# The second layer's output projection as fourteen half-size products

## What was changed

Layer 1's output projection takes the form that layer 0's has: two halves of the inner width (heads 0 to 3, heads 4 to 7), each as seven half-size products, 28 products of twelve matmuls in all. `ODD_ORDER` gives the order of the steps; the sums of y blocks are made by DVE (`odd_less`), the sums of weight blocks by adding DMAs of POOL (`out_sum_4` to `out_sum_7`). `hi7` and `out_high` on ACT, `lo7` and `out_low` on DVE split weights and y blocks. The pieces of the last two heads move to earlier products: the tiles of head 7 from the products 5 and 6 to 2 and 3, its transposes from product 10 to 7. The tail after it takes layer 0's order. Of the two functions `odd_out` below, the one with `hi7` runs on ACT, the one with `lo7` on DVE. The lists for layer 0 and the renaming are left out.

```diff
+ODD_LEFTS = ((0, 1), (0, 2), (0, 5), (0, 6), (1, 1), (0, 4), (0, 7), (0, 3), (1, 2), (1, 5), (1, 6), (1, 3),
+             (1, 7), (1, 4))
+ODD_SUMS = ((0, 5), (0, 6), (0, 3), (0, 7), (1, 5), (1, 6), (1, 3), (1, 7))
+ODD_PLACES = {0: ((0, 1), (0, 3)), 1: ((0, 2), (1, 5), (1, 4)), 2: ((0, 5), (1, 3)), 3: ((0, 6), (1, 6)),
+              4: ((1, 1), (1, 2), (1, 7)), 5: ((0, 4),), 6: ((0, 7),)}
+LEFTS_OF = (OUT_LEFTS, ODD_LEFTS)
+SUMS_OF = (OUT_SUMS, ODD_SUMS)
+PLACES_OF = (OUT_PLACES, ODD_PLACES)
+PLACE_OF = [{what: place for place, users in places.items() for what in users} for places in PLACES_OF]
+BEFORE_IN_PLACE = [{users[n]: users[n - 1] for users in places.values() for n in range(1, len(users))}
+                   for places in PLACES_OF]
...
 STEPS += [(u, p) for u in range(LEAD, UNITS) for p in order(u)]
+ODD_STEP = len(STEPS)
+STEPS += [(OUT_OF[1] + h, p) for h, p in ODD_ORDER]
+END = len(STEPS)
...
@@ -789,13 +791,21 @@
                 head_root(2 * j - 2)
                 head_root(2 * j - 1)
             late_sums(8 + 2 * j)
+        out_sum_5(1, 0)
+        out_sum_5(1, 1)
         head_root(6)
+        out_sum_6(1, 0)
         head_root(7)
+        out_sum_4(1, 0)
+        out_sum_6(1, 1)
+        out_sum_7(1, 1)
+        out_sum_4(1, 1)
+        out_sum_7(1, 0)
         post(1, 0)
         post(1, 1)
-        post(1, 2)
         pre(8)
         pre(9)
+        post(1, 2)
         post(1, 3)
         pre(10)
         pre(11)
...
         def odd_out():
-            s, n = S_OUT[1], N_OUT[1]
-            for q in range(4):
-                odd_tail(q)
-                hi(s + q + 2)
-            p_high(1)
-            for t in range(TILES):
-                act.wait_ge(product_ready, n + t + 1)
-                c = 40 + 2 * t
-                square_any(bank[t][:, :], sums[:, c:c + 1], post_sum)
-            for q in range(4, 7):
-                hi(s + q + 2)
-
-            def y_square(t):
-                act.wait_ge(product_ready, n + 4 + t + 1)
-                c = 41 + 2 * t
-                square_any(bank[4 + t][:, :], sums[:, c:c + 1], post_sum)
-
-            y_square(0)
-            y_square(1)
-            ple_norm(1, 0)
...
+            num_copy(6, 2, 6)
+            num_copy(6, 3, 7)
+            scale_rows(7, 4)
+            hi7(ODD_STEP + 2)
+            exponents(7)
+            out_high(1, 0, 7)
+            hi7(ODD_STEP + 3)
+            out_high(1, 0, 3)
+            num_copy(7, 0, LAST_NUM[0])
+            out_b_copy(1, 0)
+            out_b_copy(1, 1)
+            for n in range(1, TILES):
+                num_copy(7, n, LAST_NUM[n])
+            hi7(ODD_STEP + 4)
+            y_copy(6, 0, LAST_Y[0])
+            y_copy(6, 1, LAST_Y[1])
+            hi7(ODD_STEP + 5)
+            y_copy(7, 0, LAST_Y[0])
+            y_copy(7, 1, LAST_Y[1])
+            out_high(1, 1, 2)
+            hi7(ODD_STEP + 6)
+            out_high(1, 1, 5)
+            out_high(1, 1, 6)
+            hi7(ODD_STEP + 7)
+            out_s5_copy(1, 0)
+            out_high(1, 1, 3)
+            out_s5_copy(1, 1)
+            hi7(ODD_STEP + 8)
+            out_high(1, 1, 7)
...
@@ -1754,11 +1734,25 @@
                                      b_tok[:, g:g + 1], gu[:, :, (g % 4) * P:(g % 4 + 1) * P], ALU.add,
                                      ALU.mult).then_inc(yb_ready, 1)
 
+        def odd_less(h, p):
+
+            dve.wait_ge(out_sum, out_sum_count(1, h, p) - 1)
+            x1, x2, y1, y2 = [out_raw(1, h, q) for q in (1, 7, 2, 4)]
+            if p == 5:
+                dve.wait_ge(y32_odd, 8 * h + 8)
+                dve.tensor_tensor(x2, x2, y2, ALU.subtract).then_inc(out_sum, 1)
+            if p == 6:
+                dve.tensor_tensor(x1, x2, x1, ALU.subtract).then_inc(out_sum, 1)
+            if p == 3:
+                dve.tensor_tensor(y1, x1, y1, ALU.add).then_inc(out_sum, 1)
+            if p == 7:
+                dve.scalar_tensor_tensor(x2, x1, -1.0, y2, ALU.mult, ALU.subtract).then_inc(out_sum, 1)
...
         def odd_out():
-            s = S_OUT[1]
-            for q in range(4):
-                odd_tail(q)
-                lo(s + q + 2)
-                if q == 1:
-                    head_scale(7)
-            p_low(1)
-            for q in range(4, 7):
...
-            x_low(7, 3)
+            for tp in range(2):
+                z_gate(3, 2 + tp)
+                o_gate(3, 2 + tp)
+            head_norm(6)
+            scaled_args(7, 4)
+            make_state(7, 0, 5)
+            make_state(7, 1, 7)
+            probs(7, 6)
+            lo7(ODD_STEP + 2)
+            make_state(7, 2, 5)
+            head_scale(6)
+            out_low(1, 0, 7)
+            lo7(ODD_STEP + 3)
+            out_low(1, 0, 3)
+            head_norm(7)
+            lo7(ODD_STEP + 4)
+            head_scale(7)
+            lo7(ODD_STEP + 5)
+            out_low(1, 1, 2)
+            odd_less(1, 5)
+            lo7(ODD_STEP + 6)
+            out_low(1, 1, 5)
+            odd_less(1, 6)
+            lo7(ODD_STEP + 7)
+            out_low(1, 1, 6)
+            odd_less(1, 3)
+            odd_less(1, 7)
+            lo7(ODD_STEP + 8)
+            out_low(1, 1, 3)
+            out_low(1, 1, 7)
+            out_c_make(1, 0)
 
         def tail(l):
...
@@ -2265,10 +2251,7 @@
                     make_state(x, 0, 7)
                 if k == 6:
                     s5_make(u, 1)
-                if step_of(u, k) + 2 < len(STEPS):
-                    lo7(step_of(u, k) + 2)
-                else:
-                    lo(S_OUT[1] + k - 5)
+                lo7(step_of(u, k) + 2)
                 if k == 0 and j:
                     head_scale(x - 1)
                 if j == 0 and k == 1:
@@ -2297,9 +2280,23 @@
                     if u not in LAST:
                         s6_add(u + 1)
                     one_head(x + 1)
-                if u == LAST[1] and k >= 1:
-                    y_low(2 * k - 2)
-                    y_low(2 * k - 1)
+                if u == LAST[1]:
+                    if k == 1:
+                        out_low(1, 0, 1)
+                    if k == 2:
+                        odd_less(0, 5)
+                        out_low(1, 0, 2)
+                    if k == 3:
+                        out_low(1, 0, 5)
+                        odd_less(0, 6)
+                    if k == 4:
+                        out_low(1, 0, 6)
+                        odd_less(0, 3)
+                    if k == 5:
+                        out_low(1, 1, 1)
+                        odd_less(0, 7)
+                    if k == 6:
+                        out_low(1, 0, 4)
 
         odd_oz(0)
         for j in range(1, 4):
...
-        def out_product(h, p, tp):
-
-            g = STEP[OUT + h, p]
+        def out_product(l, h, p, tp):
+
+            g = STEP[OUT_OF[l] + h, p]
             r = ring(g)
-            place = OUT_PLACE[h, p]
+            place = PLACE_OF[l][h, p]
             if tp == 0:
-                pe.wait_ge(y_ready, out_left_count(h, p))
+                pe.wait_ge(y_ready, out_left_count(l, h, p))
             if h == 0:
                 if p == 1:
...
-                if p == 5:
+                    pe.wait_ge(a_free, 2 * LAST[l] + tp + 1)
+                if p == 5 and l:
+                    pe.wait_ge(num_used, 4 * 7 + 2 * tp + 1)
+                elif p == 5:
                     pe.wait_ge(y32_b, 8)
                 if p in (2, 6):
-                    pe.wait_ge(out_b_copied, tp + 1)
+                    pe.wait_ge(out_b_copied, 2 * l + tp + 1)
...
-        def odd_out():
-            l = 1
-            s = S_OUT[1]
-            for nb in range(2):
-                for q in range(4):
-                    if nb == 0 and q < 3:
-                        pe.wait_ge(y_ready, len(OUT_LEFTS) + 4 * q + 4)
-                    elif nb == 0:
-                        pe.wait_ge(y_ready, len(OUT_LEFTS) + 16)
-                    sl = s + 4 * nb + q
-                    u = LAST[l]
-                    for t in range(TILES):
-                        if q == 0 and nb == 0:
-                            pe.wait_ge(a_free if t < 2 else b_free, 2 * u + t % 2 + 1)
-                        if q == 0 and nb == 1 and t < 2:
-                            pe.wait_ge(c_free, 2 * u + t + 1)
-                        if q == 0 and nb == 1:
-                            pe.wait_ge(y32_odd, 16)
-                        done = token_tile(sl, t, 4 * nb + t, None, 4 * q, 4, q == 0, q == 3)
-                        if q == 3:
-                            done.then_inc(product_ready, 1)
-                        if nb == 0:
-                            odd_end(4 * q + t)
-                    if q < 3:
-                        done.then_inc(half_used, 1)
-
         def tail(l):
-            if l:
-                odd_out()
             s = S_PLE[l]
 
...
@@ -2848,33 +2805,33 @@
                 pe.wait_ge(c_free, 2 * LAST[1] + 1)
                 row_of_head(7, 4)
             if i == 1:
+                pe.wait_ge(num_used, 4 * 6 + 3)
```

(217 more changed lines are left out.)

442 lines of the change are left out of this document (138 added, 304 removed).

## The computation

```python
# D_MODEL 1024, SEQ 512, two layers; layer 0: conv_gmlp_mixer, layer 1: mlstm_mixer
for i in range(DEPTH):
    xn = rmsnorm(h, pre_g[i])
    y = mixer_i(xn, ...)                      # ends in  y (512 x 2048) @ w_out (2048 x 1024)
    h = h + rmsnorm(y, post_g[i])
    gate = sigmoid(rmsnorm(h, ple_g[i]) @ w_ple_gate[i])
    h = h + gate * (p[i] @ w_ple[i])

# layer 1, mlstm_mixer, 8 heads of 256 columns; its last lines:
hc = moveaxis(hc, 2, 3).reshape(bsz, seq, 2048)
y = hc * sigmoid(o) * silu(z)
return y @ w_out
```

## The kernel as it stood

| | before |
|---|---|
| median of 3 runs | 975.31 us (975.27 to 977.23) |
| the profiled execution's own time | 976.82 us |
| its span in the trace | 975.1 us |
| busy PE / DVE / ACT / POOL | 963.0 / 670.6 / 524.8 / 101.7 us |
| PE instructions | 4470 |
| chain of work that ended last | PE 95%, DVE 2%, DMA 1% |
| longest waits of PE | 2.5 us for a DMA at the start, 2.4 us in layer 0's output projection, 2.0 us between the layers |

### Its profile

How to read it: one execution, slowest core, us unless ns; L and a number is a source line. 1 busy time by engine, 2 the same in 40 slices (tenths; PEclk the granted TensorE clock), 3 DMA queues, 4 the chain that set the end, 5 groups by cost and what they waited for, 6 DMA issues and landing times.

```text
span 975.1 us, 12032 instructions
## 1 busy us (share of the span) xinstructions
PE 963.0 (99%) x4470; PEld 796.6 (82%) x4470; DVE 670.6 (69%) x885; ACT 524.8 (54%) x839; POOL 101.7 (10%) x136
## 2 busy tenths in 40 slices
PE   8999999999999999999999999999999999999998
PEld 7888888888877887887887888888888888888887
DVE  6767787786879677749796756775576676421835
ACT  6444554555455575636565656556563775441732
POOL 2020100101000013104010101010101000000500
PEclk9999999999999999999999999999999999999999
DMA  9665947749486974745956647382938163242122
GB/s 337 203 156 146 260 152 192 182 133 285 117 233 187 264 174 159 230 117 132 321 146 178 162 141 186 117 227 90 248 128 214 23 173 129 87 172 87 44 87 87
DMA packets 26268, 163.50 MB, mean 168 GB/s; under 512 B 3297, under 2 KB 3681, under 8 KB 8418
## 3 DMA queue, kind: packets, MB, share of 16 engines
q1 hardware_dynamic: 18722, 108.20, 29.1%
q0 software_dynamic: 7488, 54.53, 28.8%
HBM read 158.53 MB, written 4.19 MB: 167 GB/s over the span
## 4 chain that ended last, share of the span: by engine, by line
PE 95%; DVE 2%; DMA 1%; issue 1%; ACT 1%; POOL 0%; DVEq 0%; ACTq 0%
PE bank L2424 18%; PE bank L2427 18%; PE bank L2426 17%; PE bank L2330 6%; PE bank L2331 6%; PE bank L2332 6%; PE bank L2457 3%; PE bank L2460 3%; PE bank L2459 3%; PE bank L2481 1%; PE bank L2482 1%; PE bank L2483 1%; PE bank L2741 1%; DMA raw<-in_slots 1%; PE bank L2745 1%; PE bank L2723 1%
## 5 line engine op out<-in xcount | busy, mean ns | idle before, releaser
L1575 DVE TENSOR_TENSOR w_lo<-raw,w_hi 128x1024 fp32r<-128x1024 f32 x230 | 271.4, 1221 | 155.2 <-ACT w_hi L876 150.4
L2424 PE MATMUL bank<-w_hi,l_hi 128*128 128x512 f32 x784 | 317.1, 404 | 0.0
L2427 PE MATMUL bank<-w_hi,l_lo 128*128 128x512 f32 x784 | 306.4, 391 | 0.0
L2426 PE MATMUL bank<-w_lo,l_hi 128*128 128x512 f32 x784 | 306.0, 390 | 0.0
L876 ACT ACTIVATE w_hi<-raw 128x1024 fp32r<-128x1024 f32 x230 | 230.8, 1055 | 110.4 <-DMA raw<-in_slots 60.0
L2424 PEld LDWEIGHTS bank<-w_hi,l_hi 128*128 128x128 f32 x784 | 147.7, 188 | 32.2 <-DVE s L1693 1.7
L2427 PEld LDWEIGHTS bank<-w_hi,l_lo 128*128 128x128 f32 x784 | 147.5, 188 | 31.5
L2426 PEld LDWEIGHTS bank<-w_lo,l_hi 128*128 128x128 f32 x784 | 147.8, 189 | 30.5 <-issue 1.0
L702 POOL DMA_DIRECT2D raw<-in_slots x44 | 39.1, 970 | 463.8 <-DVE w_lo L1575 438.0
L1540 DVE TENSOR_TENSOR w_lo<-raw,w_hi 128x1024 fp32r<-128x1024 f32 x36 | 42.4, 1220 | 55.9 <-ACT w_hi L813 55.9
L813 ACT ACTIVATE w_hi<-raw 128x1024 fp32r<-128x1024 f32 x36 | 36.2, 1058 | 65.3 <-PE bank L2332 62.8
(11 more groups left out here) (263 smaller groups left out, 1339.8 us busy)
## 6 DMA issues: line engine op xcount, KB each, us to landing
raw<-in_slots SPq DMA_DIRECT2D x87, 1024.0 KB, 6.8
raw<-in_slots POOLq DMA_DIRECT2D x52, 1024.0 KB, 9.0
h<-in_x SPq DMA_DIRECT2D x8, 512.0 KB, 7.2
out<-h SPq DMA_DIRECT2D x4, 512.0 KB, 7.8
h<-out SPq DMA_DIRECT2D x4, 512.0 KB, 7.8
out<-h SPq DMA_DIRECT2D x7, 256.0 KB, 2.0
raw<-in_slots SPq DMA_DIRECT2D x2, 512.0 KB, 6.0
g_post<-in_g_rows SPq DMA_DIRECT2D x2, 512.0 KB, 8.3
```

Source lines behind the costliest of these rows:

```text
L1575: dve.tensor_tensor(w7_lo[:, ring(g), c], raw7[:, source(*STEPS[g]), c], w7_hi[:, ring(g), c].bitcast(F32), ALU.subtract).then_inc(w7_lo_r ...
L2424: pe.matmul(dst[:, :], left_hi, w7_hi[:, r, c], start=(first and k == 0), stop=False, skip_group_check=True)
L2426: pe.matmul(dst[:, :], left_hi, w7_lo[:, r, c], start=False, stop=False, skip_group_check=True)
L2427: done = pe.matmul(dst[:, :], left_lo, w7_hi[:, r, c], start=False, stop=(k == 3), skip_group_check=True)
```

## Forecast, written ahead of the run

TensorE was taken to set the time in layer 1's output projection: 975.3 us before, minus 10.4 for saved matmuls, plus 3 for new waits, gave 968 us (968.0 predicted), between 964.3 and 973.5.

## On the chip

Slower: a run takes 0.53% more time than it did.

The kernel became slower: 980.43 us (median of 8 runs, 977.74 to 983.6) against 975.51 us before (8 runs beside them), a ratio of 1.0053 with a 95% interval of 1.004 to 1.0065. The profiled execution took 979.87 us with a span of 978.1 us.

What follows compares the result with a forecast made beforehand.

Steps and rivals of the forecast that it cites:

- 48 matmuls go, 10.2 to 10.7 us: In layer 1's output projection, 32 products of twelve matmuls become 28, taking 10.2 to 10.7 us off TensorE.
- VectorE has hardly slack: In layer 1's output projection, VectorE gains some 31 us; it needs 4.9 us per 24-matmul step, TensorE 5.1.
- 2 to 4 us of new waits: New TensorE waits, 2 to 4 us, at the last heads' earlier work and in the steps with sums.
- The other side: Fuller VectorE and queued adding DMAs make TensorE wait about 1 us in most steps, 14 in all: 979 us; slower 0.09.
- The tail keeps its length: The tail after layer 1's output projection was claimed to take as long as before.

## Review

### Why the prediction was wrong

**The main cause.** The kernel became slower because TensorE waited for two weight sums. The projection is done in two halves, each as seven half-size products; ScalarE and VectorE split every weight block in a high and a low part before TensorE uses it. Product 6 of each half needs product 5's weight block with another added to it, by a DMA of GpSimd into the same buffer. That DMA can start only after VectorE has split the old block, and the new order put product 6 directly behind product 5. From the end of that split TensorE had 11.7 us of other work in the first half and 10.3 in the second. The first sum arrived 12.5 us after its issue and had to be split behind that. The second arrived after 7.9 us, and with its split and that of a y block behind it on VectorE the chain took 13.0. With both sums left out and all else kept, the kernel took 968.75 us and not 980.43. With nothing left out, and only one other step put between products 5 and 6, which gave TensorE over 17 us of work in between, it took 968.89 us. Some 11.5 us, more than the whole gain, hung on that order.

**"48 matmuls go, 10.2 to 10.7 us": right.** Back-to-back matmuls start 0.227 us apart, which makes it 10.9 us. With the order mended, the stage took 89.4 us against 96.8 before.

**"VectorE has hardly slack": not what made the kernel slower.** The forecast priced VectorE's added work at 31 us, and its busy time rose by 31.1 (670.6 to 701.7). But it counted only work. In the 14 us with the worst hole VectorE was busy for 9.70, and in front of its split of the first sum it stood idle for 12.00 us. The two runs at about 969 us left it all its added work, so that work isn't the cause of the loss. It may be behind what they still wait for: 2.0 and 2.2 us, in a stretch in which VectorE is busy for 12.31 and 12.54 of 14 us.

**"2 to 4 us of new waits": the step that failed.** It was 12.6 us in three waits (6.6, 2.7, 3.3), and 3.0 us more at half clock behind two of them. With 15.6 for the forecast's 3 and 10.9 for the gain, its sum gives 975.5 - 10.9 + 15.6 = 980.2 us, and 980.43 was measured. The forecast never set the adding DMA's latency against the time between the split that frees its buffer and the product that uses it. The two orders, each as (half, product), show the difference. Layer 0 goes ... (0, 5), (1, 2), (1, 5), (0, 6), (1, 6) ..., with two steps between products 5 and 6 of the first half and one in the second. The new order goes ... (0, 5), (0, 6), (1, 2), (1, 5), (1, 6) ..., with none in either. With one step put between them, the stage took 89.4 us. That is 3.5 more than 85.9, which is its 96.8 us before less the 10.9 of saved matmuls. So the new waits are there within the forecast's 2 to 4, and the 968.89 us of that run are near its 968: its other terms held.

**The other side, "about 1 us in most steps, 979 us": a good number by luck.** It named a full VectorE and adding DMAs queued behind the work that finishes the last two heads. The waits were not spread, VectorE was not full where the longest lay, and the late sums waited for a split, not for such work on GpSimd: the idle time before both issues ended with VectorE's split.

**What lengthened the first sum.** The 2 MB of h, to which the layer's output is added, were loaded at the same moment (issued at 832.48 us, the sum at 832.88). With h loaded later, the sum came after 7.9 us and the kernel took 975.67 us, 4.8 less. The Trainium skill, DMA: Bandwidth & Descriptors, section SWDGE vs HWDGE vs iDMA, says that DMAs from GpSimd and from the other engines feed different queues of the same 16 engines, which take turns; the traces agree, with 12.5 us beside h and 7.9 without. The second sum came in 7.9 us, with no h beside it, and still made TensorE wait, so the traffic is not the whole cause.

**The order on VectorE and ScalarE.** Work that was ready (the scaling of head 7, the last one) stood behind the split that waited for the sum. With it put in front, TensorE's first wait fell from 6.6 to 2.5 us, but the kernel stayed at 980.11 us: TensorE came earlier to the second late sum, which took 10.4 us there beside 1.4 MB of other loads, and waited 7.2 us for it.

**What stays open.** The third wait, for a subtraction that stands behind two splits on VectorE, is 2.0 and 2.2 us in the two runs at about 969 us, so most of its 3.3 us has a cause of its own. Whether the amount of VectorE's work or its order makes it was not separated: moving that subtraction was not tried. The kernel with one step more between products 5 and 6 took about 969 us, and removing this wait too would by its size bring it to 967, an estimate from those rows.

**"The tail keeps its length": right**, 62.2 us before, 62.5 after.

### What to carry to other kernels

When a buffer is filled, used and then added to, give the chain a clock of its own: end of the first use, issue, landing, split; and count how much work the bounding engine has in between. Here the chain took 13.0 us where TensorE had work for 10.3. A new order of steps that looks like a proven one can still take away exactly the step that hid such a chain. A wait that is shortened where a second late transfer follows gives nothing back until that one is early too.

### What the runs showed of the hardware

- An adding DMA of 1 MB took 7.9 us from issue to landing with no other transfer beside it (the first sum, with h loaded later), 12.5 us beside the 2 MB of h from another engine's queue, and 10.4 and 10.6 us beside 1.4 MB of loads from that queue (the second sum, in the two runs with head 7's scaling put first).
- Behind idle times of 6.6 and 3.3 us TensorE ran at half clock (0.43 us between matmuls and not 0.227) for a while, which cost about 1.5 us each time. The length of the wait alone does not say when this happens: behind 2.7 us in the same trace matmuls started 0.23 us apart, and behind 2.2 us in the run at 968.89 us again 0.43. The Trainium skill, TensorE: Matmul & The Clock Gate, section What's actually happening, says that the clock is gated to half after idleness and given back after work; the trace agrees, with a granted clock of 0.76 in the 14 us that hold the first wait.
